# Sample attention: whole pages in one transfer, issued by SyncE alone

## The edit

A page's keys and values come in one transfer of 256 KB. The pages of a turn lie in four quads of four pages, two sets of quads for alternate turns. The turned keys are written back over the keys they came from, so `SKT` is gone, and the scores read them there. GpSimd issues nothing in this stage any more, and its copies of the queries (`SQB`) are gone: TensorE reads `QZ`. SyncE's program is written out turn by turn, without a loop; it issues the 16 pages of a turn and then its window, which has three buffers. A quad of turn t waits until the back of turn t-2 has used its values. In the back the pages' values are ordered so that a quad is one group, the window's other tiles come last, and the window's part is added to the output later.

```diff
+        SKV = [[at(o, 2048).rearrange("p (s c) -> p s c", s=4) for o in quads]
+               for quads in ((8192, 10240, 0, 2048), (4096, 12288, 14336, 16384))]
...
+        def quad_load(eng, t, c, pages, loaded):
+
+            if t >= 2:
+                eng.wait_ge(sa_used, START.sa_used + 6 * (t - 2) + c + 2)
+            for s in pages:
+                page = eng.value_load(ptab[0:1, NPG * t + 4 * c + s:NPG * t + 4 * c + s + 1], min_val=0, max_val=POOL - 1)
+                eng.dma_start(SKV[t % 2][c][:, s, :], I["csel"][bass.ds(page, 1), :, :].rearrange("a p c -> (a p) c")
+                              ).then_inc(loaded[t % 2][c], 16)
...
-            def keys(t):
-                for half in range(2):
-                    sp.wait_ge(sa_ft, t.value(10, -6 + 4 * half, base=START.sa_ft))
-                    for p in range(8):
-                        page = sp.value_load(ptab[0:1, bass.ds(t.at(NPG, 8 * half + p), 1)], min_val=0, max_val=POOL - 1)
-                        sp.dma_start(SK[half][:, p, :], I["csel"][bass.ds(page, 1), :, 0:256].rearrange("a p c -> (a p) c")
-                                     ).then_inc(sa_k[half], 16)
-
             def window(t):
-                sp.wait_ge(sa_used, t.value(6, -6, base=START.sa_used))
-                sp.dma_start(SWI[t.n], I["win"][bass.ds(t.at(1), 1)].rearrange("a (s p) c -> (a p) s c", p=128)
-                             ).then_inc(sa_w[t.n], 16)
...
+                if t >= 3:
+                    sp.wait_ge(sa_used, START.sa_used + 6 * (t - 2))
+                sp.dma_start(SWI[t % 3], I["win"][t:t + 1].rearrange("a (s p) c -> (a p) s c", p=128)
+                             ).then_inc(sa_w[t % 3], 16)
...
+            quad_load(sp, 0, 0, range(4), sa_lo)
+            quad_load(sp, 0, 1, range(4), sa_lo)
+            sp.wait_ge(pa_t, BANKS_OF_P * (UNITS - 2))
+            quad_load(sp, 0, 2, range(4), sa_lo)
+            sp.wait_ge(pa_t, BANKS_OF_P * (UNITS - 1))
+            quad_load(sp, 0, 3, range(4), sa_lo)
+            sp.wait_ge(pa_s, PT * UNITS)
+            window(0)
             sp.wait_ge(pa_mix, 6)
...
+            for t in range(1, NB):
+                for c in range(4):
+                    quad_load(sp, t, c, range(4), sa_lo)
+                window(t)
...
-            pool.wait_ge(pa_mix, 6)
-            with pool.Fori(0, NB // 2) as i:
-                for n in range(2):
-                    t = Turn(i, n, 2)
-                    if n == 0:
-                        queries(t)
-                    pool.wait_ge(sa_used, t.value(6, -6, base=START.sa_used))
-                    for p in range(NPG):
-                        if n == 0 and p == NPG // 2:
-                            queries(Turn(i, 1, 2))
-                        page = pool.value_load(ptab[0:1, bass.ds(t.at(NPG, p), 1)], min_val=0, max_val=POOL - 1)
-                        pool.dma_start(SV[n][:, p, :], I["csel"][bass.ds(page, 1), :, 256:512].rearrange("a p c -> (a p) c")
-                                       ).then_inc(sa_v[n], 16)
...
-                            nc.scalar.copy(SKT[:, :, 256 * j:256 * j + 256],
-                                           PS[:, 6 + j % 2, :].rearrange("p (g c) -> p g c", g=2)).then_inc(sa_fa, 1)
+                            nc.scalar.copy(SKV[t.n % 2][j // 2][:, 2 * (j % 2):2 * (j % 2) + 2, 0:256],
+                                           PS[:, 6 + j % 2, :].rearrange("p (q c) -> p q c", q=2)).then_inc(sa_fa, 1)
...
-                tiles += [(SM[:, 128 * j:128 * j + 128], SV[n][:, j, :], sel, j == 0, j == NPG - 1) for j in range(NPG)]
-                tiles.insert(7, (SM[:, 2048:2112], Vn[0:NS, 0, :], sel, False, False))
+                late = tiles[4:]
+                tiles[4:] = [(SM[:, 128 * j:128 * j + 128], SKV[n][j // 4][:, j % 4, 256:512], sel, j == 0, False)
+                             for j in range(NPG)]
+                tiles += [(SM[:, 2048:2112], Vn[0:NS, 0, :], sel, False, True)] + late
```

More of the change, by code:

```diff
@@ L306, in build @@
         KCp = at(25728, 128).rearrange("p (g n) -> p g n", g=2)
[L308 to L321, removed]
+        SKV = [[at(o, 2048).rearrange("p (s c) -> p s c", s=4) for o in quads]
+               for quads in ((8192, 10240, 0, 2048), (4096, 12288, 14336, 16384))]
+        SWKT = at(18432, 1024).rearrange("p (g c) -> p g c", g=2)
+        SM = at(19456, 2112)
+        SIMP = at(21568, 130)
+        SCH = at(21698, 128)
+        SSC = at(21826, 40)
+        SMB = at(21866, 40)
+        SM8 = at(21906, 8)
+        SNM = at(21914, 64)
+        SS2 = at(21978, 40)
+        SO = at(22018, HD)
+        SPC = [at(31808, 128), at(22082, 128)]
+        SWI = [at(o, 2048).rearrange("p (s c) -> p s c", s=4) for o in (26112, 28160, 6144)]
         SPT = [at(30208 + 512 * n, 512).rearrange("p (s c) -> p s c", s=4) for n in range(2)]
         SW = at(31232, 576)
-        SPC = [at(31808, 128), at(20756, 128)]
-        SO = at(20500, HD)
         gfin = at(8192, 1024)
@@ L395, in build @@
         fut_set = sem("future_set")
-        sa_v = [sem(f"sa_v{n}") for n in range(2)]
-        sa_k = [sem(f"sa_k{n}") for n in range(2)]
-        (sa_qb, sa_cs, sa_cm, sa_ce, sa_cn, sa_imp, sa_mask, sa_ft, sa_fa, sa_fd, sa_s, sa_m, sa_p,
+        sa_lo = [[sem(f"sa_pages01_{n}_{c}") for c in range(4)] for n in range(2)]
+        (sa_cs, sa_cm, sa_ce, sa_cn, sa_imp, sa_mask, sa_ft, sa_fa, sa_fd, sa_s, sa_m, sa_p,
          sa_bt, sa_ba, sa_bd, sa_used, sa_mix, sa_y, sa_done) = [
-            sem("sa_" + n) for n in ("q_set", "cmp_scored", "cmp_max", "cmp_exp", "cmp_normed", "imp",
+            sem("sa_" + n) for n in ("cmp_scored", "cmp_max", "cmp_exp", "cmp_normed", "imp",
                                      "mask", "k_turned", "k_took_act", "k_took_dve", "scored", "max", "probs",
                                      "p_turned", "p_took_act", "p_took_dve", "values_used", "mixed", "y_turned", "y_took")]
-        sa_w = [sem(f"sa_w{n}") for n in range(2)]
+        sa_w = [sem(f"sa_w{n}") for n in range(3)]
         sa_part = sem("sa_part_scored")
@@ L643, in _ @@
             sp.wait_ge(kv_stored, KV_STORED)
-            def keys(t):
-                for half in range(2):
-                    sp.wait_ge(sa_ft, t.value(10, -6 + 4 * half, base=START.sa_ft))
-                    for p in range(8):
-                        page = sp.value_load(ptab[0:1, bass.ds(t.at(NPG, 8 * half + p), 1)], min_val=0, max_val=POOL - 1)
-                        sp.dma_start(SK[half][:, p, :], I["csel"][bass.ds(page, 1), :, 0:256].rearrange("a p c -> (a p) c")
-                                     ).then_inc(sa_k[half], 16)
-            def window(t):
-                sp.wait_ge(sa_used, t.value(6, -6, base=START.sa_used))
-                sp.dma_start(SWI[t.n], I["win"][bass.ds(t.at(1), 1)].rearrange("a (s p) c -> (a p) s c", p=128)
-                             ).then_inc(sa_w[t.n], 16)
-            keys(Turn(0, 0, 2))
-            sp.wait_ge(pa_mix, 6)
[L659 to L662, removed]
-                for n in range(2):
[L664 to L669, removed]
+            def window(t):
+                if t >= 3:
[10 more added lines that the diff above has]
+            window(0)
+            sp.wait_ge(pa_mix, 6)
+            for t in range(1, NB):
+                for c in range(4):
+                    quad_load(sp, t, c, range(4), sa_lo)
+                window(t)
+            sp.wait_ge(sa_used, START.sa_used + 6 * (NB - 1))
+            load_w(B_OUT1)
+            sp.wait_ge(sa_used, START.sa_used + 6 * (NB - 1) + 2)
+            load_w(B_OUT1 + 1)
             sp.wait_ge(sz_done, 1)
@@ L1567, in front @@
             def front(t, prev):
-                n = t.n % 2
+                n, number = t.n % 2, t.at(1)
                 pe.wait_ge(sa_ba, t.value(3, -3, base=START.sa_ba))
@@ L1574, in front @@
                     if j < 8:
[L1575 to L1581, removed]
+                        if j % 2 == 0:
+                            pe.wait_ge(sa_lo[n][j // 2], 64 * (t.i + t.n // 2 + 1))
+                        for q in range(2):
+                            for g in range(2):
+                                ins = turn(PS[:, 6 + j % 2, 256 * q + 128 * g:256 * q + 128 * g + 128],
+                                           SKV[n][j // 2][:, 2 * (j % 2) + q, 128 * g:128 * g + 128])
                     else:
                         if j == 8:
-                            pe.wait_ge(sa_w[n], pair_value(t, 16))
+                            pe.wait_ge(sa_w[number % 3], 16 * (number // 3 + 1))
                         for p in range(4):
-                            ins = turn(PS[:, 6 + j % 2, 128 * p:128 * p + 128], SWI[n][:, p, 128 * (j - 8):128 * (j - 7)])
+                            ins = turn(PS[:, 6 + j % 2, 128 * p:128 * p + 128], SWI[number % 3][:, p, 128 * (j - 8):128 * (j - 7)])
                     ins.then_inc(sa_ft, 1)
                     if j == 1:
-                        pe.wait_ge(sa_qb, t.value(1, 1))
```

(33 more changed lines are left out.)

## What the kernel has to compute

```python
past = pool[phys, :, :, gi, :]                       # selected branch: blocks found through the page table
kw = jnp.concatenate([win_state.astype(kvw.dtype), kvw], axis=1)
o_c, o_s, o_w = nsa_core(q, pos, kc_blk, vc_blk, gather_sel, n_sel_blocks, kw, kw_pos)
...
p_c = masked_softmax(s_c, blk_end[None, :] <= q_pos[:, None])      # compressed blocks; they choose what is selected
_, idx = lax.top_k(score, min(N_SEL, n_sel_blocks))
s_s = jnp.einsum('bqgrd,bgqnkd->bgrqnk', q, kv_g[..., 0, :]) * scale
o_s = jnp.einsum('bgrqnk,bgqnkd->bqgrd', p_s.astype(dt), kv_g[..., 1, :])
...
o = gates[:, :, 0, :, :, None] * o_c + gates[:, :, 1, :, :, None] * o_s + gates[:, :, 2, :, :, None] * o_w
```

## The kernel as it stood

| | |
|---|---|
| time, median of 3 runs | 1150.43 us (1146.55 to 1152.43) |
| profiled execution | 1158.34 us, span 1156.7 us |
| TensorE busy | 1025.1 us (89%) |
| VectorE, ScalarE, GpSimd busy | 603.5, 297.5, 109.8 us |
| DMA over the span | 147.78 MB, mean 128 GB/s |
| key half pages, SyncE | 128 of 128 KB, median 3.0 us from issue to landing |
| value half pages, GpSimd | 128 of 128 KB, median 3.3 us |
| windows, SyncE | 8 of 1024 KB, median 6.4 us |
| 960 to 1006 us: DMA share, rate | 0.81, 253 GB/s |

### Its profile

One profiled execution on the slowest core, in us unless ns is written; L12 is line 12 of the kernel. 1 busy time (PEld: TensorE's weight loads), 2 busy tenths in 40 slices (PEclk: granted clock), 3 DMA queues, 4 the chain that ended last, 5 costly groups with the idle time before them and its releaser, 6 DMA issues.

```text
span 1156.7 us, 18963 instructions
## 1 busy us (share of the span) xinstructions
PE 1025.1 (89%) x6558; PEld 632.2 (55%) x6558; DVE 603.5 (52%) x1341; ACT 297.5 (26%) x721; POOL 109.8 (9%) x197
## 2 busy tenths in 40 slices
PE   4999999999879979899999987768988698898897
PEld 2476676776544444675574474435545455565443
DVE  2205889776445655896000025268885456555213
ACT  4210001010430131111101124246663334433102
POOL 0000000000000000000000023200000444432000
PEclk9999999999879989999999978779999899999899
DMA  7443664353514565763012111420001878866202
GB/s 313 142 113 110 182 182 126 105 165 114 184 46 101 163 243 190 205 181 110 5 69 73 37 55 38 143 73 1 1 1 46 254 235 261 248 203 206 103 1 82
DMA packets 55964, 147.78 MB, mean 128 GB/s; under 512 B 10441, under 2 KB 38602, under 8 KB 49098
## 3 DMA queue, kind: packets, MB, share of 16 engines
q1 hardware_dynamic: 49738, 129.89, 35.5%
q0 software_dynamic: 6144, 16.79, 4.6%
HBM read 139.63 MB, written 15.27 MB: 134 GB/s over the span
## 4 chain that ended last, share of the span: by engine, by line
PE 62%; DVE 16%; DMA 6%; SPq 6%; issue 6%; ACT 4%; POOL 0%; DVEq 0%; ACTq 0%; POOLq 0%
PE PS L1131 55%; PE PS L1134 7%; DMA arena<-in_ccmp 3%; SPq L648 3%; SPq L649 2%; DVE arena L1725 2%; DVE arena L1726 2%; DVE arena L2002 2%; DVE arena L1983 2%; ACT arena L1045 1%; DVE arena L1696 1%; DMA arena<-in_win 1%; DMA arena<-in_cmem 1%; DVE arena L1728 1%; DVE arena L1815 1%
## 5 line engine op out<-in xcount | busy, mean ns | idle before, releaser
L1131 PE MATMUL PS<-arena 128*32 128x64 f32 (+16 forms) x5460 | 862.2, 383 | 38.8 <-DVE arena L1736 6.7
L1131 PEld LDWEIGHTS PS<-arena 128*128 128x128 f32 (+5 forms) x5460 | 499.2, 153 | 384.5 <-issue 243.3
L1134 PE MATMUL PS<-arena 128*128 128x128 f32 (+3 forms) x1098 | 178.5, 307 | 85.2 <-ACT arena L810 15.2
L1134 PEld LDWEIGHTS PS<-arena 128*128 128x128 f32 (+3 forms) x1098 | 134.1, 156 | 132.0 <-issue 82.2
L1725 DVE TENSOR_TENSOR arena<-arena 128x2048 f32<-128x2048 f32 x32 | 73.2, 2288 | 19.9 <-DMA arena<-in_ccmp 18.8
L779 POOL DMA_DIRECT2D arena<-in_csel x128 | 68.8, 538 | 99.4 <-issue 99.4
L1726 DVE TENSOR_TENSOR arena<-arena 128x2048 f32<-128x2048 f32 x32 | 73.1, 2285 | 0.0
L1913 DVE SCALAR_TENSOR_TENSOR arena<-arena 128x576 f32<-128x576 f32 x8 | 5.8, 756 | 129.0 <-ACT arena L964 128.8
L1045 ACT ACTIVATE arena<-arena 128x512 f32<-128x512 f32 (+3 forms) x96 | 52.7, 552 | 36.8 <-DVE arena L1983 36.6
L1983 DVE CUSTOM_DVE_ANT_0 arena<-PS,arena 128x512 f32<-128x512 f32 (+3 forms) x96 | 41.2, 486 | 6.3 <-PE PS L1131 6.3
L1881 DVE TENSOR_TENSOR arena<-arena,PS 128x512 f32<-128x512 f32 x16 | 11.0, 687 | 63.9 <-PE PS L1131 63.8
(11 more groups left out here) (180 smaller groups left out, 563.1 us busy)
## 6 DMA issues: line engine op xcount, KB each, us to landing
arena<-in_wall SPq DMA_DIRECT2D x20, 2048.0 KB, 9.6
arena<-in_ccmp SPq DMA_DIRECT2D x128, 256.0 KB, 3.8
arena<-in_csel SPq DMA_DIRECT2D x128, 128.0 KB, 3.0
arena<-in_csel POOLq DMA_DIRECT2D x128, 128.0 KB, 3.3
arena<-in_cmem SPq DMA_DIRECT2D x32, 256.0 KB, 3.9
arena<-in_win SPq DMA_DIRECT2D x8, 1024.0 KB, 6.4
out_win_s<-in_win SPq DMA_DIRECT2D x1, 8064.0 KB
arena<-in_xp SPq DMA_DIRECT2D x1, 2048.0 KB, 16.5
```

What stands on the lines that cost most here:

```text
L1131: return nc.tensor.matmul(out, lhsT, rhs, start=start, stop=stop, skip_group_check=True)
L1134: return nc.tensor.transpose(out, in_, ident[0:in_.shape[0], 0:in_.shape[0]])
```

## Forecast, written ahead of the run

A closed loop of SyncE's issuing and buffer release bounds each turn: pages 17.3, window issue 0.4, landing 5.3, value groups 5.8, together 28.8 us. Six turns cost 37 us, less small gains: net +31, 1181 us, range 1164 to 1194 us.

## Measured

The kernel now needs 4.6% more time.

The changed kernel took 1204.33 us (median of 3 runs, 1204.13 to 1209.59) against 1150.43 us: slower, ratio 1.0462 (95% interval 1.0427 to 1.0497). The forecast of slower held, the size did not: the time lies above the range of 1164 to 1194 us.

A forecast was written before the change was run, and what follows sets the result against it.

The forecast's parts named there:

- the loop closes: Sample attention: page buffers come free only after the next turn's front, which waits for its window; 28.8 us a turn.
- The pages' term: SyncE's queue, each turn: sixteen whole pages issued one every 1.08 us, 17.3 us together.
- The rival forecast: Sample attention's transfers: wide rows relieve the DMA engines, both waits go, 19.4 us, giving 1131 us; faster by over 0.5%: 0.06.
- the window's landing: End of each turn's transfers: 5.3 us after its issue, down from 6.7 us because value loads beside it go.
- from there to the end of the second value group: TensorE in each turn, from the window's landing to the second value group done: 5.8 us.
- six turns of 6.1 us: Sample attention: each turn takes 28.8 us, 6.1 more than before; six turns cost 37 us.
- 3 us for the first turn: Start of sample attention: the first turn gains about 3 us.
- get back a few: TensorE: resting more, it may regain a few us; no exact size stated.

## Looking back

### Why the direction was right and the size wrong

**The main cause.** A quad, a buffer of four whole pages, holds a page's values until the back of turn t-2, and the engines run that back after the front of turn t-1, which itself waits for the last transfer of t-1. With two sets of buffers SyncE therefore cannot issue ahead: each turn is the sum of issuing, landing and TensorE's way to the release, 31.4 us in place of 22.7 us a turn. With the release moved to before that front (the pages' values are left out and the window's multiplied in their place), and SyncE still issuing every whole page alone, the kernel took 1143.14 us in place of 1204.33 us. The serial issuing is the longest piece of that loop: with four page issues a turn in place of sixteen for the same bytes (from neighbouring pages, without looking up the page table) it took 1153.27 us, with GpSimd issuing half of the pages 1159.26 us.

**What was right.** The prediction read from the program that the loop closes, and that one issuer's sixteen pages stand in it whole. The pages' term was forecast at 17.3 us, sixteen times the 1.08 us from one page issue to the next earlier in the kernel, with an index known ahead. It measured 17.1 us, in part by luck: fifteen spacings of 1.11 us and one issue lie between the first page's issue and the window's. The rival forecast, that wide rows relieve the DMA engines, takes both waits away and gives 1131 us, did not come: TensorE's waits for pages and windows rose from 19.4 to 59.0 us.

**Which step failed: the window's landing was sized too short, and three smaller terms of the sum.** The forecast took a turn as the sum of the rows below. Their order and kind were right; their sizes were not.

| term of a turn | forecast | measured, mean of five turns |
|---|---|---|
| sixteen pages, first issue to the window's issue | 17.3 us | 17.1 us |
| window, from its issue to TensorE's first use | 0.4 + 5.3 us | 7.3 us |
| from there to the end of the second value group | 5.8 us | 6.2 us |
| from there to the next page's issue | no term of its own | 0.8 us |
| sum | 28.8 us | 31.4 us |

The measured starts are those of SyncE's queue and of TensorE's first use of the window: window issued at 964.99, used at 973.14, next page issued at 980.11 us in one turn; 997.32, 1005.56 and 1012.10 in the next. The last step is on the chain of work that ended last in the changed kernel (start, us, what):

```profile
1010.75 0.63 PE PS L1116 x32
1011.38 0.02 issue
1011.39 0.27 SPq L499
...
1011.70 0.15 SPq L499
...
1012.10 0.33 SPq L500
```

- The window was sized down from the 6.7 us that a row of before gave, because value transfers beside it would go. It became 7.3 us instead, the largest miss, 1.6 us a turn. It now stands right behind the turn's last pages in the same queue: of the 1.53 MB that moved from its issue at 997.3 until 1006 us, only 1.05 MB were its own. Its landing time over eight windows was 6.0 to 8.1 us, median 7.8, against a median of 6.4 before. That the pages ahead of it are the reason is likely but not shown: with the next turn's window at the same place in the queue the median was 6.5 us. The Trainium skill, in "DMA: Bandwidth & Descriptors", section "Anatomy of one DMA — SWDGE (gpsimd) path", fits about 2.0 us plus the bytes over 436 GB/s for one transfer of GpSimd's queue, which would be 4.4 us as an estimate for this megabyte; the window, in SyncE's queue behind other transfers, took 7.3 us, and the measurement decides. With the window issued a turn earlier, so that the front does not wait for it, the kernel took 1191.32 us.
- Before the first page of a turn goes out, SyncE has to load that page's number and work on registers: 1011.38 to 1012.10 us above, 0.8 us in the mean of the five turns. The forecast let the loop start again when the value group was done. Counted from there, the sixteen pages took 17.8 us up to the window's issue and not 17.3.
- TensorE's way from the window to the end of the second value group took 6.2 us. It is slowed by the waits ahead of it: eight transposes that took 1.06 us took 1.94 us after waits of 3.8 and 3.9 us, and the first value group took 1.40 us in several turns where it is 0.93 us at its fastest. The granted clock was 0.93 of full speed while the pages were issued (980.1 to 997.3 us), 0.50 while TensorE mostly waited for the last quad and the window (998.0 to 1005.5 us), which is the lower of its two levels of 1.2 and 2.4 GHz, and 0.79 over the stage against 0.94 before. The Trainium skill, in "TensorE: Matmul & The Clock Gate", section "Part 1: The HAM clock gate", says the same, that an idle TensorE is set to the half rate and a busy one to the full; the trace agrees, with 1.94 against 1.06 us. At full clock, with the buffers freed earlier, the same way took 4.8 us. The forecast was too short by only 0.4 us here, because its row of before, 962.54 to 968.3 us, also stood behind a wait and was itself slowed (3.40 us for its first sixteen operations, against 2.64 us at full clock). Where the prediction went the wrong way is the clock's effect on the whole: it expected a resting TensorE to "get back a few" microseconds, and the rests slowed it.

**The whole ledger.** The prediction added six turns of 6.1 us (37), took off 3 us for the first turn and 3 us for the clock, and gave +31 us. In the traces six turns cost 189.6 - 136.3 = 53.3 us more, or 16.3 us above the forecast. The first turn gained 6.8 us in place of 3 (its first value group at 914.55 instead of 921.31 us). The clock gave nothing back. By the seventh back the changed kernel was 46.6 us behind, and the spans differ by 45.8 us; the last projection, behind it, has a granted clock of 0.96 in both kernels and costs nothing more. The timed difference is 53.9 us, since the profiled execution of before, 1158.34 us, was itself 7.9 us above the median of its runs: a sum taken from its rows and set on top of 1150.43 us starts that much too low. Set on top of 1158.34 us, the same +31 us would have given 1189 us, still 15 us short: 16.3 us of the turns and 3 us for the clock, less the first turn's larger gain and 0.8 us at the end.

### What to carry to other kernels

Before merging two buffers into one, ask which consumer releases each of them, and what that consumer stands behind: here the keys, freed early before, inherited the release of the values, which are used last. Two sets of buffers hide nothing if the release of one lies behind the work that waits for the other; then count the turn as a sum (issuing, landing, way to release), with the last transfer's landing taken as it is in the queue behind others, with the lookup ahead of the first issue, and with the consumer at the clock it has after a wait. Check which end of the loop is cheapest to cut, an earlier release, a last transfer that is needed later, or fewer and larger issues, before adding a second issuer. The run with the early release left the pages' values out; a kernel that keeps them needs other room or another order for them, and no run here shows what that would cost.

### What had not been expected of the hardware

- Halving the number of page transfers and doubling their rows did not by itself quicken the stream of pages. While sixteen whole pages were issued (980.1 to 997.3 us) the DMA engines moved 217 GB/s at a busy share of 0.74, against 253 GB/s at 0.81 for the half pages and windows before (960 to 1006 us). The one issuer held it back, not the wide rows: 256 KB every 1.07 us is 245 GB/s at most, as an estimate from the spacing, and with two issuers the same whole pages and the window moved at 299 GB/s with a share of 0.87 (988.1 to 1005.8 us).
- That share was no measure of what they could still do. It suggested 217 / 0.74 = 293 GB/s and, with 2 us of latency, 20 us for a turn's 5.24 MB; with four neighbouring pages issued as one transfer, the bytes were there 17.3 us after the first issue, latency included, and with two issuers for single pages after 17.7 us.
- Sixteen page issues on SyncE take 17.1 us, about as long as a turn's whole 5.24 MB need to arrive: 1.07 us each, of which the transfer instruction itself is 0.33 us and loading the page's number 0.27 us. The rest goes to work on registers and to gaps.
